# Gate/up tile pairs of a feed-forward layer as seven block products in place of eight, over two of three token chunks

## What was changed

In 21 of the 22 pairs the gate and up tiles (two rows of a block matrix) times two halves of the model width (two columns) times token chunks 0 and 1 are computed by Winograd's form of Strassen's scheme. Seven products of 4 blocks are used, accumulated in PSUM where they can be; chunk 2 and the first pair go by plain products. Sums of the activations are made once at the start (VectorE, ScalarE, GpSimd); four sums of the weights are made per pair on GpSimd. The two weight slots become four of half the depth, and each pair has eight weight blocks to round and split. VectorE adds up the products. A pair has 11 products of 12 matmuls (132) in place of 12 of 12 (144).

```diff
+class Quarters:
+    ORDER = (3, 2, 1, 0)
+    FREE = (-4, -3, -1, 0, 2, 3, 4, 5)
+    def __init__(self, sem, name, st, extra):
+        self.raw = [st.raw[:, n // 2, HALF_K * (n % 2):HALF_K * (n % 2) + HALF_K] for n in range(4)]
+        self.hi = [st.w_hi[n // 2][:, HALF_K * (n % 2):HALF_K * (n % 2) + HALF_K] for n in range(4)]
+        self.lo = [st.w_lo[n // 2][:, HALF_K * (n % 2):HALF_K * (n % 2) + HALF_K] for n in range(4)]
+        self.extra = extra
+        self.arrived = [sem(f"{name}_in{n}") for n in range(4)]
+        self.summed, self.rounded, self.split, self.passed, self.cleared, self.made, self.took = (
+            sem(f"{name}_{x}") for x in ("summed", "rounded", "split", "passed", "cleared", "made", "took"))
+    def load_four(self, sp, ops, copies):
+        for n, slot in enumerate(self.ORDER):
+            dst, src = copies(slot, n, self.raw[slot])
+            sp.wait_ge(self.split, ops + (n - 3))
+            sp.sem_inc(self.cleared, 1)
+            sp.dma_start(dst, src).then_inc(self.arrived[slot], 16)
+    def round_one(self, act, j, ops, made, source, waits):
+        for sem, value in waits:
+            act.wait_ge(sem, value)
+        if made is not None:
+            act.wait_ge(self.made, made + self.FREE[j])
+        act.copy(self.hi[j % 4], source).then_inc(self.rounded, 1)
+    def split_one(self, pool, j, ops, source):
+        pool.wait_ge(self.rounded, ops + (j + 1))
+        pool.sem_inc(self.passed, 1)
+        pool.tensor_tensor(self.lo[j % 4], source, self.hi[j % 4].bitcast(F32), ALU.subtract).then_inc(self.split, 1)
+    def sum_two(self, pool, to, x, y, op):
+        pool.tensor_tensor(to, x, y, op).then_inc(self.summed, 1)
+    def round_pair(self, act, ops, made, loads, summed, until=None, first=None):
+        raw, x = self.raw, self.extra
+        sources = (raw[0], x, raw[0], x, raw[3], raw[2], raw[1], raw[0])
+        waits = ([(self.arrived[0], loads + 16)], [(self.summed, summed + 2)], [], [(self.summed, summed + 4)], [], [], [], [])
+        for j in range(8) if until is None else until:
+            own = made if first is None or j >= 4 else None
+            extra = [] if first is None or j >= 4 else [first[j // 2]]
+            self.round_one(act, j, ops, own, sources[j], waits[j] + extra)
+    def split_whole_pair(self, pool, ops, loads, summed):
+        raw, x = self.raw, self.extra
+        self.split_one(pool, 0, ops, raw[0])
+        pool.wait_ge(self.arrived[2], loads + 16)
+        pool.wait_ge(self.split, ops + 1)
+        self.sum_two(pool, raw[0], raw[2], raw[0], ALU.subtract)
+        pool.wait_ge(self.arrived[3], loads + 16)
+        pool.wait_ge(self.summed, summed + 1)
+        self.sum_two(pool, x, raw[3], raw[0], ALU.add)
+        self.split_one(pool, 1, ops, x)
+        self.split_one(pool, 2, ops, raw[0])
+        pool.wait_ge(self.arrived[1], loads + 16)
+        pool.wait_ge(self.split, ops + 3)
+        self.sum_two(pool, raw[0], raw[1], x, ALU.subtract)
+        pool.wait_ge(self.summed, summed + 3)
+        self.sum_two(pool, x, raw[2], raw[3], ALU.add)
+        for j, source in ((3, x), (4, raw[3]), (5, raw[2]), (6, raw[1]), (7, raw[0])):
+            self.split_one(pool, j, ops, source)
+    def terms(self, pe, slot, to, parts, k0=0, start=True, stop=True):
+        for k, (x_hi, x_lo) in enumerate(parts):
+            hi, lo = self.hi[slot][:, k0 + k], self.lo[slot][:, k0 + k]
+            pe.matmul(to, hi, x_hi, start=start and k == 0, stop=False, skip_group_check=True)
+            pe.matmul(to, hi, x_lo, start=False, stop=False, skip_group_check=True)
+            last = pe.matmul(to, lo, x_hi, start=False, stop=stop and k == len(parts) - 1, skip_group_check=True)
+        last.then_inc(self.made, 1)
 def feed_forward(...):
...
             def _(pool):
+                st.split_tile(pool, 0, 0, m0 + 1, KD)
+                cr.rest(pool, 0, cr.split)
+                cr.rest(pool, 1, cr.split)
+                for g, f0, n_pairs, f, size in groups:
+                    with pool.Fori(0, n_pairs) as it:
+                        wq.split_whole_pair(pool, 8 * it + (8 * (f0 - 1) + 8 * g), 16 * it + (16 * (f0 - 1) + 32 * g), 4 * it + 4 * (f0 - 1))
+                    ops = 8 * (f0 - 1 + n_pairs) + 8 * g
+                    if size == FF_DEPTH:
+                        with pool.Fori(0, 2) as it:
+                            for j, slot in enumerate(wq.ORDER):
+                                wq.split_one(pool, j, 4 * it + ops, wq.raw[slot])
+                for j, slot in enumerate(wq.ORDER):
+                    wq.split_one(pool, j, ops, wq.raw[slot])
             def _(pe):
...
+                def one_pair(it, p, g):
+                    ops, made, took = (8 * it + (8 * p + 8 * g)), (11 * it + (11 * p + 24 * g)), (9 * it + (9 * p + 24 * g))
+                    fresh = isinstance(it, int) and p + it == 0
+                    a, b, c, d, e, f = (bank(n) for n in range(6))
+                    pe.wait_ge(wq.split, ops + 1)
+                    if fresh:
+                        pe.wait_ge(st.freed, st.sets + 3 * m0 + 1)
                     else:
+                        pe.wait_ge(wq.took, took - 2)
+                    wq.terms(pe, 0, a, cr.quarter(0, 0))
+                    if fresh:
+                        pe.wait_ge(st.freed, st.sets + 3 * m0 + 6)
+                    else:
+                        pe.wait_ge(wq.took, took - 1)
+                    wq.terms(pe, 0, e, cr.quarter(0, 2), stop=False)
+                    pe.wait_ge(wq.split, ops + 2)
+                    if fresh:
+                        pe.wait_ge(cr.split, 2 * HALF_K)
+                    wq.terms(pe, 1, b, cr.corner(1))
+                    pe.wait_ge(wq.split, ops + 3)
+                    if fresh:
+                        pe.wait_ge(cr.split_late, HALF_K)
+                    wq.terms(pe, 2, c, cr.corner(2))
+                    pe.wait_ge(wq.split, ops + 4)
+                    if not fresh:
+                        pe.wait_ge(wq.took, took)
+                    wq.terms(pe, 3, d, cr.corner(0))
+                    pe.wait_ge(wq.split, ops + 5)
+                    if fresh:
+                        pe.wait_ge(cr.split_late, 2 * HALF_K)
+                    pe.wait_ge(wq.took, took + 3)
+                    wq.terms(pe, 0, c, cr.corner(3), start=False)
+                    wq.terms(pe, 0, f, cr.quarter(1, 2), stop=False)
+                    pe.wait_ge(wq.split, ops + 6)
+                    wq.terms(pe, 1, f, cr.quarter(0, 2), start=False)
+                    pe.wait_ge(wq.split, ops + 7)
+                    wq.terms(pe, 2, a, cr.quarter(1, 0), start=False)
+                    wq.terms(pe, 2, e, cr.quarter(1, 2), start=False)
+                    pe.wait_ge(wq.split, ops + 8)
+                    pe.wait_ge(wq.took, took + 4)
+                    wq.terms(pe, 3, d, cr.quarter(1, 1), start=False)
+                for g, f0, n_pairs, f, size in groups:
+                    skip = 1 if g == 0 else 0
+                    if skip:
+                        one_pair(0, 0, 0)
+                    with pe.Fori(0, n_pairs - skip) as it:
+                        one_pair(it, f0 - 1 + skip, g)
+                    p = f0 - 1 + n_pairs
+                    ops, took = 8 * p + 8 * g, 9 * p + 24 * g
+                    if size == FF_DEPTH:
+                        with pe.Fori(0, 2) as it:
+                            for q in range(4 * CH):
+                                n, c = q // CH, CHUNKS[q % CH]
+                                if q % CH == 0:
+                                    pe.wait_ge(wq.split, 4 * it + (ops + n + 1))
+                                if q < CH:
+                                    pe.wait_ge(chain, 10 * p - (7, 4, 0)[q])
+                                pe.wait_ge(wq.took, 12 * it + (took + (-2 if q < 3 else max(q - 5, 0))))
+                                wq.terms(pe, n, bank(q % 6), [(a_hi[:, k, cols(c)], a_lo[:, k, cols(c)]) for k in range(size)])
             def _(act):
...
+                cr.scale_first(act)
+                cr.round(act, 0)
+                cr.round(act, 1)
                 late.take_roots(act, sums)
...
+                def silus(it, p, g):
+                    for n, c in enumerate((1, 0)):
+                        act.wait_ge(gated, 2 * it + (2 * p + n + 1))
+                        act.activation(gate[:, c], gate[:, c], ACT.Silu).then_inc(silu, 1)
+                    act.wait_ge(wq.took, 9 * it + (9 * p + 24 * g + 6))
+                    act.activation(gate[:, 2], gate[:, 2], ACT.Silu).then_inc(silu, 1)
...
+                    with act.Fori(0, n_pairs - skip) as it:
+                        wq.round_pair(act, 8 * it + (8 * p + 8 * g), 11 * it + (11 * p + 24 * g), 16 * it + (16 * p + 32 * g), 4 * it + 4 * p)
+                        silus(it, p, g)
+                    p = f0 - 1 + n_pairs
+                    if size == FF_DEPTH:
+                        with act.Fori(0, 2) as it:
```

(212 more changed lines are left out.)

70 lines of the change are left out of this document (21 added, 49 removed).

## What the kernel has to compute

```python
D_FF = 2816
def swiglu(h, w_gate, w_up, w_down):
    return (jax.nn.silu(h @ w_gate) * (h @ w_up)) @ w_down
...
x = x + swiglu(rms_norm(x, g_ffn), w_gate, w_up, w_down)
y = rms_norm(x, g_final)
```

## Where the time went without the edit

| | before |
|---|---|
| time, median of 3 (lowest to highest) | 2176.66 us (2176.6 to 2182.54) |
| profiled execution: its own time, its span | 2181.47 us, 2179.8 us |
| granted TensorE clock, mean | 0.994 |
| PE busy | 2117.1 us (97%) |
| DVE, ACT, POOL busy | 954.2 (44%), 553.7 (25%), 619.2 (28%) us |
| load of 256 KB of w_gate or w_up, issue to landing | 3.2 us (median of 44 each) |
| load of 128 KB of w_down | 2.3 us (median of 80) |

### One profiled run, no edit

One profiled execution on the slowest core, in us unless ns is written; L12 is line 12 of the kernel. 1 busy time (PEld: TensorE's weight loads), 2 busy tenths in 40 slices (PEclk: granted clock), 3 DMA queues, 4 the chain that ended last, 5 costly groups with the idle time before them and its releaser, 6 DMA issues. The chain is left out here.

```text
span 2179.8 us, 38234 instructions
## 1 busy us (share of the span) xinstructions
PE 2117.1 (97%) x14076; PEld 1953.9 (90%) x14076; DVE 954.2 (44%) x1980; ACT 553.7 (25%) x1152; POOL 619.2 (28%) x537
## 2 busy tenths in 40 slices
PE   8999999999989999899999989999999999999998
PEld 8999999966856676599999869999999999999997
DVE  6111233245346775546661647653342332423335
ACT  4002211123355654402030431321111111111112
POOL 2323444125234443422211512122212212222120
PEclk9999999999989999999999999999999999999999
DMA  6112333374223000644111441111212111121122
GB/s 219 39 48 87 104 112 108 101 233 138 78 65 136 2 2 10 191 134 155 49 39 58 194 146 49 48 45 34 58 34 63 43 34 58 34 63 39 34 63 80
DMA packets 206650, 175.80 MB, mean 81 GB/s; under 512 B 25867, under 2 KB 186348, under 8 KB 205963
## 3 DMA queue, kind: packets, MB, share of 16 engines
q1 hardware_dynamic: 197450, 152.96, 22.9%
q0 software_dynamic: 4640, 9.61, 1.5%
q10 hardware_dynamic: 4448, 11.81, 1.4%
HBM read 147.02 MB, written 27.39 MB: 80 GB/s over the span
## 5 line engine op out<-in xcount | busy, mean ns | idle before, releaser
L152 POOL TENSOR_TENSOR tail_w_lo<-mem_last_slot,tail_w_hi 128x1024 fp32r<-128x1024 f32 (+1 forms) x94 | 183.1, 1948 | 690.0 <-ACT tail_w_hi L140 690.0
L207 PE MATMUL ff_psum<-tail_hi,tail_w_hi 128*128 128x352 f32 x1056 | 341.5, 323 | 1.0 <-PEq L2361 1.0
L208 PE MATMUL ff_psum<-tail_lo,tail_w_hi 128*128 128x352 f32 x1056 | 338.8, 321 | 0.0
L209 PE MATMUL ff_psum<-tail_hi,tail_w_lo 128*128 128x352 f32 x1056 | 338.5, 321 | 0.0
L207 PE MATMUL bank<-mix_hi,in_w_hi 128*128 128x352 f32 x840 | 272.4, 324 | 2.7 <-DVE mix_lo L969 2.7
L208 PE MATMUL bank<-mix_lo,in_w_hi 128*128 128x352 f32 x840 | 269.7, 321 | 0.0
L209 PE MATMUL bank<-mix_hi,in_w_lo 128*128 128x352 f32 x840 | 269.5, 321 | 0.0
L140 ACT CAST tail_w_hi<-mem_last_slot 128x1024 fp32r<-128x1024 f32 (+1 forms) x94 | 81.2, 864 | 509.2 <-PE ff_psum L209 433.4
L207 PEld LDWEIGHTS ff_psum<-tail_hi,tail_w_hi 128*128 128x128 f32 x1056 | 198.5, 188 | 2.0 <-issue 1.5
L208 PEld LDWEIGHTS ff_psum<-tail_lo,tail_w_hi 128*128 128x128 f32 x1056 | 198.7, 188 | 0.1
L209 PEld LDWEIGHTS ff_psum<-tail_hi,tail_w_lo 128*128 128x128 f32 x1056 | 198.1, 188 | 0.0
(11 more groups left out here) (444 smaller groups left out, 3887.2 us busy)
## 6 DMA issues: line engine op xcount, KB each, us to landing
in_raw<-w_in SPq DMA_DIRECT2D x70, 256.0 KB, 3.3
mem_last_slot<-w_gate SPq DMA_DIRECT2D x44, 256.0 KB, 3.2
mem_last_slot<-w_up SPq DMA_DIRECT2D x44, 256.0 KB, 3.2
mem_last_slot<-w_down SPq DMA_DIRECT2D x80, 128.0 KB, 2.3
gate_kept<-x_first ACTq DMA_DIRECT2D x16, 528.0 KB, 2.7
uv<-gate_kept SPq DMA_DIRECT2D x16, 528.0 KB, 4.5
mem_ring<-cache_mem_v SPq DMA_DIRECT2D x8, 1024.0 KB, 13.6
mem_ring<-cache_mem_k SPq DMA_DIRECT2D x7, 1024.0 KB, 6.3
```

The source lines that it names most:

```text
L152: pool.tensor_tensor(lo, raw, hi.bitcast(F32), ALU.subtract).then_inc(self.split, 1)
L207: pe.matmul(out, hi, x_hi, start=k == 0, stop=False)
L208: pe.matmul(out, hi, x_lo, start=False, stop=False)
L209: last = pe.matmul(out, lo, x_hi, start=False, stop=k == len(terms) - 1)
```

## On the chip

Slower: a run takes 2.5% more time than it did.

The changed kernel took 2233.77 us (median of 4; 2231.25 to 2243.04) beside 2179.6 us for the kernel before on the same chip: 1.0253 times as long, 95% interval 1.0213 to 1.0293. It is slower, by about 54 us. The profiled execution's span is 2234.6 us, 54.8 us more than before.

A forecast was written before the change was run, and what follows sets the result against it. It expected a GpSimd ring of about 23 us, not TensorE, to bound pairs behind another. Little more than 10 us gained, against about 5 us (start) and 3 us (last chunk): 2176.7 less 5, about 2172 us, 8 in 10 between 2148 and 2192.

The forecast's parts named there:

- TensorE is the bound before: Gate/up pairs: TensorE busy without a gap, one matmul in 0.159 us; 1.9 us saved per pair, 40 us if still the bound.
- GpSimd's passes form a ring: Within a pair: GpSimd's twelve passes, busy 15.9 us, wait in a cycle with loads and roundings, closing in about 23 us.
- the load's ring: From the fourth split's end, raw slot 0 is reloaded after about 9.3 us; roundings and GpSimd passes follow, about 23 us in all.
- the forecast's ring: A pair behind another was predicted to take about 23 us, as before, set by GpSimd's passes and the reload of raw slot 0.
- The first pair of each group gains its 1.9 us: First pair of each of six groups, its weights coming during the down projection: 1.9 us saved each, little more than 10 us.
- The start: Start of the stage: the extra activation sums on VectorE and ScalarE were predicted to cost about 5 us.
- The last chunk: Last token chunk: five dependent VectorE steps, including a cast, were predicted to cost about 0.5 us in a group, 3 us.
- The strongest way to slower: In pairs: longer hand-offs to GpSimd or passes held up by VectorE, cycle of 24.2 us over 14 pairs, about 2192 us.

## Looking back

### Why the prediction was wrong

The forecast was 2172 us, about no change; measured were 2233.8 us against 2179.6. The main cause is that the pair's weight preparation, not TensorE, sets the pair: GpSimd's twelve passes, ScalarE's order and one VectorE sum, v, form a closed ring of 24.2 to 24.4 us, where 132 matmuls at the old pace need 20.95 us. With the four weight sums left out a pair took 21.7 us and the kernel 2193.7 us, 40 us less. The second cause is the start: with the activation sums left out the kernel took 20.2 us less. With both left out it took 2172.1 us. A third loss, at the ends of the groups, is read from the trace alone.

- TensorE is the bound before, and 252 fewer matmuls are worth 40 us if it stays the bound: right. Nothing in the runs contradicts 0.159 us for a matmul.
- GpSimd's passes form a ring, so that TensorE doesn't stay the bound: right in kind. The ring was put at about 23 us, through the reload of raw slot 0, with ScalarE's silus ending nearly as late. Here a step failed. The silu of chunk 2 ended 10.5 us after the fourth split (1739.86 to 1750.31), not 9.3 us, because TensorE's next product first waited 1.0 us for v, a VectorE sum that the count had left out. With the rounding put ahead of that silu, ScalarE did wait for the load of slot 0, a chained pair took 22.8 to 23.4 us, near the forecast, and the kernel took 2212.3 us, 21.5 us less. With VectorE's next three sums put ahead of the end of the last chunk instead, the wait for v was gone, most chained pairs took 22.9 to 23.7 us, and the kernel took 2223.9 us, 9.9 us less. So the load's ring was sized rightly and was not the longest one. 15 chained pairs (those right behind another) times 3.3 us over 20.95 make 49 us lost; the forecast's ring, 2.1 us over, would have made about 31.
- The first pair of each group gains its 1.9 us: right for the groups behind the first. Those pairs take 21.1 us and show no wait of TensorE.
- The start was put at 5 us, a figure worked out from no row of the trace, and measured 20.2 us. VectorE ran without a gap from 1400 to 1454 us, and ScalarE held the norm's roots back behind eight roundings that wait for VectorE. The missed step was to lay these sums into the order of each engine: they stand ahead of the roots and of the evictions that free PSUM, and the first pair's v came 8.7 us late.
- The last chunk was put at 0.5 us per group, 3 us. Measured: a group of the changed kernel takes 142.7 us; 137.7 less four times 1.9 is 130.1, three chained pairs add 9.8, and 2.8 us are left for its end, five times; the last end has a single wait of 6.4 us. Together about 20 us with the end. The step that failed is that only the last chunk would be late. The last products of a pair give VectorE four or five dependent steps each, and one product is only 1.9 us long, so VectorE is behind for all three chunks, as TensorE's waits in the first group's first down tile show. No run took this cost away.

```profile
1518.56 0.42 PE L2613 MATMUL ff_psum<-a_hi,tail_w_hi 128*128 128x352 f32 x1 [0.85 <-DVE a_lo L2890]
...
1521.41 0.43 PE L2613 MATMUL ff_psum<-a_hi,tail_w_hi 128*128 128x352 f32 x1 [0.67 <-DVE a_lo L2890]
...
1524.09 0.43 PE L2613 MATMUL ff_psum<-a_hi,tail_w_hi 128*128 128x352 f32 x1 [0.48 <-DVE a_lo L2890]
```

- The strongest way to slower was a ring stretched to 24.2 us, put at 2192 us. The ring came out so; the 2192 lacked the start and the group ends. By the prediction's own figures it would be 2189 us (14 pairs times 1.2 us over 2172), and 15 pairs are chained, not 14.

Of the 62 us between forecast and measurement, the ring's 1.2 us in 15 pairs makes 18, the start 15 and the group ends about 17.

VectorE's lateness in the ring goes with waiting beside GpSimd. Timeline of a pair of the changed kernel: L2938 multiplies two SBUF tiles, L2888 is the cast, L2890 the subtraction, all SBUF to SBUF; L2935 and L2941 read PSUM:

```profile
1755.62 0.51 DVE L2935 TENSOR_TENSOR qk<-ff_psum,qk 128x352 f32<-128x352 f32 x1
1756.25 1.64 DVE L2938 TENSOR_TENSOR qk<-qk 128x352 f32<-128x352 f32 x1
1758.04 1.20 DVE L2888 CAST a_hi<-qk 128x352 f32 x1
1759.36 1.50 DVE L2890 TENSOR_TENSOR a_lo<-qk,a_hi 128x352 f32 x1
1760.78 0.51 DVE L2941 TENSOR_TENSOR qk<-ff_u,ff_psum 128x352 f32<-128x352 f32 x1
```

```profile
1756.22 1.29 POOL L2576 TENSOR_TENSOR tail_w_lo<-w_extra,tail_w_hi 128x512 fp32r<-128x512 f32 x1 [0.91 <-ACT tail_w_hi L2571]
1757.47 1.57 POOL L2576 TENSOR_TENSOR tail_w_lo<-mem_last_slot,tail_w_hi 128x512 fp32r<-128x512 f32 x1
1759.19 1.29 POOL L2579 TENSOR_TENSOR mem_last_slot<-mem_last_slot,w_extra 128x512 f32<-128x512 f32 x1
1760.56 1.46 POOL L2579 TENSOR_TENSOR w_extra<-mem_last_slot 128x512 f32<-128x512 f32 x1
```

Each of these three SBUF operations of VectorE starts within a GpSimd pass and ends 0.2 to 0.4 us after that pass does: 1757.89 behind 1757.51, 1759.24 behind 1759.04, 1760.86 behind 1760.48. Beside an idle GpSimd the same three took 0.52, 0.34 and 0.53 us (1521 to 1524 us). L2941, which has a PSUM operand, took 0.51 us inside the pass that began at 1760.56. The Trainium skill ("SBUF — State Buffer", section "SBUF: two separate sides") says that the pair of SBUF ports that GpSimd shares with VectorE is an exclusive lock: a GpSimd instruction, or a VectorE operation with two SBUF inputs or in a two-port mode, holds it for a whole instruction if it starts first, and the other waits. The trace agrees, with these ends. No run takes this waiting away by itself: without the weight sums GpSimd still makes eight passes per pair.

The pieces sum: 40 us expected and 54.8 lost make 94.8. The ring has 49, the start 20, the five group ends 14. The remaining 12 lie in the last group's end, in the closing products, where the granted clock was also lower (0.81 from 2180 to 2195 us), and in the first of the changed pairs, which took 24.0 us even without the activation sums, where a pair without waits took 21.0.

### What to carry to other kernels

Count a scheme that saves matmuls by what each pair asks of every other engine, and by the longest ring through them: four more passes of 1.4 us per pair on an engine that was 28% busy cost 40 us here, all that the 252 matmuls of 0.159 us saved could give. Follow the ring through each engine's program order, not only through the buffers: one silu ahead of one rounding was worth 21.5 us here. Sums made only once can cost nearly their full length where they stand ahead of the operations that free PSUM at the start of a stage: these took VectorE 23 us and cost 20.

### What the runs showed of the hardware that was not expected

A VectorE operation from SBUF to SBUF that started early in a GpSimd pass took 0.9 to 1.6 us in place of 0.34 to 0.53, for plain two-input products too and not only for the cast that showed it before.

A short wait of TensorE costs more than the idle time shown: in a chained pair 1.6 and 1.0 us are shown, and the pair takes 24.2 us against 21.1 for a pair without waits, so about 0.25 us more for each wait. After a wait the first matmul lasts 0.42 us, not 0.32.

The long waits at the start also took TensorE's clock down. Windows of the changed kernel in which the waits of 7.3 and 8.7 us end (at 1422.99 and 1455.18 us), and one between them:

```profile
core 0: us, PE busy (x) PEld busy (x) DVE busy (x) ACT busy (x) POOL busy (x), PEclk, DMA share, GB/s
1420.00:1430.00 10.00, 7.01 (x27) 6.54 (x28) 9.97 (x11) 5.38 (x10) 7.54 (x7) 0.60 0.01 2
1430.00:1440.00 10.00, 8.56 (x54) 8.27 (x53) 9.93 (x11) 5.34 (x10) 4.03 (x3) 1.00 0.00 0
...
1450.00:1460.00 10.00, 4.82 (x20) 4.85 (x21) 6.64 (x14) 0.50 (x1) 0.10 (x1) 0.56 0.18 53
```

The granted clock averaged 0.60 and 0.56 there, so TensorE was for most of these windows at the lower of its two levels, 1.2 GHz; in the window between them it had the full 2.4 GHz. Most chained pairs, with waits of 1 to 2 us, kept 1.00. Two of the 15 did not, though their waits for a split were only 2.1 and 1.8 us: the granted clock was 0.93 from 1476 to 1501 us and from 1780 to 1805 us, and each of these pairs took 25.0 us. What set them apart from the others is open.
